# Sample-attention steps at other k steps of a projection, and a split cache load

**Profiler page.** The page is one execution under the profiler, slowest core; times in us unless marked ns, Lnnn a source line. Parts: engine busy times, 40 slices in busy tenths (PEclk is TensorE's granted clock), DMA queues, the critical chain, the costliest instruction groups (busy, mean ns, idle before and its releaser), DMA issues.

```text
span 1103.0 us, 15274 instructions
## 1 busy us (share of the span) xinstructions
PE 1030.6 (93%) x5833; PEld 896.1 (81%) x5833; DVE 602.3 (55%) x1164; ACT 451.2 (41%) x762; POOL 213.2 (19%) x297
## 2 busy tenths in 40 slices
PE   6999999979999976899999898999999999999997
PEld 5889879979999965677777776887888999998884
DVE  5544222232235255888888876444778655564213
ACT  5340110120121354777677672323276655563101
POOL 2210569000000313532331113001021001100000
PEclk9999999989999968999999999999999999999998
DMA  8661024105110500000000121322311111031222
GB/s 272 175 215 44 20 83 100 39 20 153 39 39 20 172 0 1 1 1 1 1 1 2 44 110 58 112 81 98 103 39 39 41 44 46 24 153 64 95 81 81
DMA packets 64566, 74.79 MB, mean 68 GB/s; under 512 B 13665, under 2 KB 48529, under 8 KB 64494
## 3 DMA queue, kind: packets, MB, share of 16 engines
q1 hardware_dynamic: 61902, 70.75, 20.5%
q0 software_dynamic: 2496, 3.04, 0.9%
q10 hardware_dynamic: 96, 0.03, 0.0%
HBM read 62.17 MB, written 16.34 MB: 71 GB/s over the span
## 4 chain that ended last, share of the span: by engine, by line
PE 74%; DVE 12%; ACT 6%; issue 5%; DMA 2%; POOL 1%; DVEq 0%; SPq 0%; ACTq 0%; POOLq 0%
PE ps L1459 68%; PE ps L1463 6%; DVE region_w L2381 3%; DMA region_w<-in_w_in_a 2%; ACT p_hl L1301 2%; ACT region_w L1293 2%; DVE p_hl L2406 1%; DVE region_w L2507 1%; DVE region_w L2509 1%; ACT w_fm_hl L1202 0%; ACT parts L1309 0%; DVE w_fm_hl L2123 0%; DVE gated_w L2417 0%; DVE region_w L2526 0%; DMA region_w<-in_x_prompt 0%
## 5 line engine op out<-in xcount | busy, mean ns | idle before, releaser
L1459 PE MATMUL ps<-hT_hi,w_fm_hl 128*128 128x352 f32 x768 | 155.2, 331 | 1.5 <-DVE region_w L2131 1.5
L1459 PE MATMUL ps<-h1T_hi,w_c_hl 128*128 128x352 f32 x768 | 149.9, 328 | 2.6 <-DVE h1T_lo L2437 1.5
L1459 PEld LDWEIGHTS ps<-h1T_hi,w_c_hl 128*128 128x128 f32 x768 | 129.0, 190 | 4.8 <-ACT region_w L1419 1.7
L1459 PEld LDWEIGHTS ps<-hT_hi,w_fm_hl 128*128 128x128 f32 x768 | 128.8, 192 | 3.4 <-issue 3.2
L1463 PE MATMUL ps<-ident,region_w 128*128 128x128 f32 (+1 forms) x696 | 108.1, 281 | 12.5 <-ACT region_w L1293 6.9
L1463 PEld LDWEIGHTS ps<-ident,region_w 128*128 128x128 f32 (+1 forms) x696 | 87.0, 145 | 37.7 <-DVE p_hl L2406 6.8
L2406 DVE TENSOR_TENSOR p_hl<-ps,p_hl 128x512 fp32r<-128x512 f32 x132 | 90.9, 689 | 46.3 <-ACT p_hl L1301 45.2
L1459 PE MATMUL ps<-p_hl,v_hl 128*128 128x512 f32 x264 | 95.7, 444 | 12.2 <-DVE p_hl L2406 8.7
L1301 ACT CAST p_hl<-ps 128x512 fp32r<-128x512 f32 x132 | 77.5, 587 | 70.8 <-PE ps L1463 69.7
L1293 ACT ACTIVATE region_w<-region_w,negm 128x640 f32<-128x640 f32 (+7 forms) x128 | 94.1, 737 | 5.3 <-DVE negm L2381 4.2
L2381 DVE CUSTOM_DVE_ANT_0 region_w<-ps,region_w 128x640 f32<-128x640 f32 (+7 forms) x128 | 88.5, 700 | 5.3 <-PE ps L1459 4.8
(11 more groups left out here) (341 smaller groups left out, 1804.1 us busy)
## 6 DMA issues: line engine op xcount, KB each, us to landing
region_w<-in_x_prompt SPq DMA_DIRECT2D x16, 512.0 KB, 4.0
region_w<-in_w_in_c SPq DMA_DIRECT2D x16, 512.0 KB, 3.9
region_w<-in_w_in_a SPq DMA_DIRECT2D x12, 512.0 KB, 3.9
rel_rows_dram<-rel_line_dram SPq DMA_DIRECT2D x8, 576.0 KB, 13.3
region_y<-in_w_in_a SPq DMA_DIRECT2D x8, 512.0 KB, 5.7
region_y<-in_cache_nsa SPq DMA_DIRECT2D x16, 256.0 KB, 2.9
region_w<-rel_rows_dram SPq DMA_DIRECT2D x16, 256.0 KB, 5.3
region_w<-in_w_out_a SPq DMA_DIRECT2D x2, 2048.0 KB, 7.5
```

The lines of the kernel that those rows point to most:

```text
L1459: return nc.tensor.matmul(out, l, r, start=start, stop=stop, skip_group_check=True)
```

**Starting point.**

| | before |
|---|---|
| median of 3 runs | 1105.69 us |
| the profiled execution | 1104.79 us |
| its span in the trace | 1103.0 us |
| TensorE matmul busy | 1030.6 us (93%) |
| VectorE busy | 602.3 us (55%) |
| ScalarE busy | 451.2 us (41%) |
| the chain that ended last | PE 74%, DVE 12%, ACT 6%, issue 5%, DMA 2% |
| mean granted TensorE clock | 0.977 of full speed |

**Computes.**

```python
proj = jnp.einsum('btd,de->bte', h, w_in)                    # h is 1056 x 1024 with the samples
q, kv6, g_logit, z_nsa, u, v, z_g = jnp.split(proj, idx, axis=-1)
past = cache_nsa[a][page_table].reshape(dec_b, past_len, 4, NSA_KV_HEADS, HEAD_DIM)
full = jnp.concatenate([past_kv, new_rows], axis=1)          # samples only
kc = jnp.einsum('bngd,de->bnge', jnp.mean(fb[:, :, :, 0] + pe, axis=2), w_cmp[0])   # vc likewise
o_c = softmax(q kc + bias) vc ; o_s = softmax(q k_s + bias) v_s ; o_w = softmax(q k_w + bias) v_w
o = g[0] * oc + g[1] * osl + g[2] * ow                       # then times silu(z_nsa)
```

**Modification.** The table of steps gets new places: the same 26 steps in the same order, most at a later k step, some in the next chunk. The copies that lay out the queries of the samples (`sample_queries`) run on VectorE ahead of taking out step w1 of half 1 instead of ahead of step m. The load of the caches is split in two functions; for half 0 the pages are issued behind the weights of chunk 8 as before, and the windows behind the weights of chunk 9. In the kernel before, `pages` and `wins` were loaded by one function at both places.

```diff
-SAMPLES = [("p0", 1, 4, 0), ("p1", 1, 4, 2), ("a", 1, 4, 4), ("w0", 1, 4, 6), ("w1", 1, 5, 0), ("m", 1, 5, 2), ("c", 1, 5, 4),
-           ("ss", 1, 5, 6), ("sw", 1, 6, 0), ("ts", 1, 6, 3), ("tw", 1, 6, 4), ("v", 1, 6, 6), ("r", 1, 7, 0),
-           ("p0", 0, 8, 2), ("p1", 0, 8, 4), ("a", 0, 8, 6), ("w0", 0, 9, 0), ("w1", 0, 9, 2), ("m", 0, 9, 4), ("c", 0, 9, 6),
-           ("ss", 0, 10, 0), ("sw", 0, 10, 2), ("ts", 0, 10, 5), ("tw", 0, 10, 6), ("v", 0, 11, 0), ("r", 0, 11, 3)]
+SAMPLES = [("p0", 1, 4, 2), ("p1", 1, 4, 3), ("a", 1, 4, 5), ("w0", 1, 4, 7), ("w1", 1, 5, 3), ("m", 1, 5, 4), ("c", 1, 5, 6),
+           ("ss", 1, 6, 2), ("sw", 1, 6, 4), ("ts", 1, 7, 1), ("tw", 1, 7, 2), ("v", 1, 7, 4), ("r", 1, 7, 6),
+           ("p0", 0, 8, 6), ("p1", 0, 8, 7), ("a", 0, 9, 2), ("w0", 0, 9, 3), ("w1", 0, 9, 4), ("m", 0, 9, 5), ("c", 0, 9, 7),
+           ("ss", 0, 10, 2), ("sw", 0, 10, 4), ("ts", 0, 11, 1), ("tw", 0, 11, 2), ("v", 0, 11, 4), ("r", 0, 11, 6)]
...
-            def load_cache(f):
+            def load_pages(f):
...
+
+            def load_wins(f):
                 for s in range(HALF):
...
                 if n == 1:
-                    load_cache(1)
+                    load_pages(1)
+                    load_wins(1)
                 if n == 8:
-                    load_cache(0)
+                    load_pages(0)
+                if n == 9:
+                    load_wins(0)
...
-                if (name, f) == ("m", 1):
+                if (name, f) == ("w1", 1):
                     sample_queries()
```

**Effect.** New time over old: 0.9958, so close to no change.

| | before | after |
|---|---|---|
| median | 1105.11 us (15 runs, 1102.63 to 1107.15) | 1100.14 us (15 runs, 1097.40 to 1104.87) |
| the profiled execution | 1104.79 us | 1097.40 us |
| its span | 1103.0 us | 1095.6 us |
| TensorE matmul busy | 1030.6 us | 1027.7 us |
| last silu of the projection starts at | 382.15 us | 374.47 us |

The ratio is 0.9958, 95% interval 0.9944 to 0.9972: 4.6 us less (0.0042 x 1105.1), with 5.0 us between the medians. The traced execution of the changed kernel is the fastest of its 15, so its trace flatters the change by some 2.7 us (1100.14 - 1097.40).

A forecast was written before the change was run, and what follows sets the result against it. In chunks 4 to 11 TensorE was taken to set the time, stalled by VectorE's program order. 7.7 + 3.2 - 0.3 - 2.4 = 8.2 us less gave 1097.5 us, 80% range 1094.5 to 1101.5.

The forecast's parts named there:

- The clock behind the long waits: Granted clock, mean 0.54 and 0.75 over 6 us after the two long waits: some 3.2 us more come back.
- Step c: At k step 6 of chunk 5 it still follows the query copies: an estimated 0.3 us of wait added.
- Step v: At k step 4 of chunks 7 and 11 it needs the copies of ts and tw: about 1.2 us wait each.
- The pages: Second half's pages come nearer to the weights of chunk 9, but land with 2 to 4 us to spare.
- A reading of the trace that was off: Chunk 11, kernel before: VectorE reaches the next sample copy at 318.59, when TensorE is past k step 4.
- 7.7 us of waits: Chunks 4 to 11: four TensorE waits of 3.1, 2.9, 1.2 and 0.5 us removed, 7.7 in all.
- forecast 8.2: Whole kernel: sum of the terms, 8.2 us less, all on the path.
- the later stages only shift: Stages behind the projection: they only move forward, with the work itself unchanged; no size of their own.

**Why the direction was right and the gain smaller than forecast.**

**The main cause.** The kernel became 4.6 us faster (ratio 0.9958) since TensorE no longer waits in chunks 4 to 6 of the projection for results of the sample steps that VectorE takes out only behind its split of the next chunk's weights, which ends 6 to 7 us into a chunk, and that ScalarE in part works on after that. Before, TensorE waited 1.2, 2.9 and 3.1 us in chunks 4, 5 and 6, and 0.5 us in chunk 11; after, none of these is left. The steps come in two halves, the first in chunks 4 to 7 and the second in chunks 8 to 11. With the first half's steps alone back at their old places the kernel took 1106.7 us, against 1100.1 us for the changed kernel and 1105.1 us for the one before, so none of the gain comes without the new places of that half. With one of its steps alone put back (c, which compresses the means of the pages, in chunk 5 at k step 4 instead of 6), one wait of 2.8 us returned and the time rose to 1104.0 us.

**The clock behind the long waits: right in kind, too small in size.** I had counted 3.2 us of low clock as removed with them. After the change the stretch from 226 to 232 us ran at 1.00 (2.4 GHz) where it had been at 0.54, and with c put back it was at 0.50 (1.2 GHz) again. But the count rested on two stretches of 6 us, of which the first ended before the low clock did, and took 1.1 us off as lying under the waits. Stretches that hold all of the low clock of the kernel before (length, busy us of each engine, clock, DMA share, GB/s) are:

```profile
226.00:234.00 8.00, 7.16 (x30) 6.66 (x34) 1.34 (x11) 0.00 (x0) 0.00 (x0) 0.57 0.01 2
246.00:252.00 6.00, 5.74 (x28) 5.61 (x29) 1.75 (x7) 1.40 (x3) 0.00 (x0) 0.72 0.00 0
```

That is 3.4 + 1.7 = 5.1 us of full speed. The clock was still at 1.00 until 226.5 and until 247.0, and the waits ended at 226.84 and 246.26, so only 0.2 us of it lay under a wait: 4.9 us came back and not 3.2. The Trainium skill, "TensorE: Matmul & The Clock Gate", section "What's actually happening", says that half rate is the default state and that activity lifts it; these rows agree.

**Step c: a small miss.** I forecast 0.3 us of wait for it at its new place, k step 6 of chunk 5; there is none.

**Step v: the term that cost most.** This step multiplies the probabilities with the values. I counted 1.2 us of wait for it in each of chunks 7 and 11, 2.4 in all, and said that the clock stays at full speed behind waits so short, since it had done so behind the one of 1.2 us. The waits were 1.4 us each, and in both traces of the changed kernel the clock behind the first fell to 0.76 over 7 us, 1.7 us of full speed. That is 2.8 + 1.7 = 4.5 us in each trace and not 2.4. With v one k step later and nothing else changed the kernel took 1095.6 us instead of 1100.1, which is also 4.5 us (the 95% intervals of the two ratios to the kernel before, 0.9894 to 0.9929 and 0.9940 to 0.9975, lie apart, but leave some 2.7 us either way).

**The pages: a miss that was small in time.** I expected the pages and the weights of chunk 9 to land with 2 to 4 us to spare. There was nothing to spare: one trace of the changed kernel waits 0.6 us for a page, the other 0.4 us for those weights. I had looked at the megabytes, but what holds the weights up most is SyncE, which takes 8.4 us to read eight page numbers and issue eight transfers ahead of them. The weights also land more slowly there, in 4.5 to 6.25 us against a median of 3.8 to 3.9 for such loads. With the numbers read ahead of SyncE's wait for the last step of the first half the issue took 5.2 us and both waits went, for a median of 1099.3 us, which is within the uncertainty of 1100.1. The Trainium skill, "DMA: Bandwidth & Descriptors", section "Issuing engines are not separate DMA queues", calls the time to initiate a transfer usually small against the transfer; here 1.0 us of issue a page stands against 3.0 us to landing, and the sum of eight is what a later load waits for.

**A reading of the trace that was off.** I wrote that in chunk 11 of the kernel before TensorE is past k step 4 when VectorE reaches the next sample copy (318.59 us). There it was at the end of k step 2, as step v stood ahead of k step 0 and the step after it, ahead of k step 3, ran at 319.77. No term of the sum rested on it.

**The account, and what was luck in it.** Between the first trace of the changed kernel and that of the kernel before, the measured terms are 7.7 us of waits and 4.9 us of low clock gone, and 2.8 us of waits and 1.7 us of low clock at v and 0.6 us for a page come: 7.5 us less. The last silu of the projection starts 7.7 us earlier, so the account closes to 0.2 us. That this is near the forecast 8.2 is in part luck: the low clock that went was 1.7 us more than forecast, v and the page cost 2.7 us more, and step c 0.3 us less.

**What stays open.** The medians are only 5.0 us apart, as that trace is of the fastest of 15 executions, 2.7 us below their median. Where the usual execution loses these 2.7 us was not traced. In the second trace of the changed kernel 1.7 us went to a low clock at 28 to 36 us, ahead of the change; the trace with the first half's old places has the same there (0.59 and 0.98 over 4 us each), so it does not come from the new places. Whether the later stages only shift, as forecast, also differs: from the last silu to the end took 720.9 us before and 721.1 and 721.0 us in the two traces of the changed kernel, but 722.7 to 722.8 us in the three of kernels with v later, the page numbers read ahead, or both. Whether the executions near 1104 us have low clock behind both waits of v isn't known. The place of the query copies and the split load were never undone under the new places of the first half, so their own share, if any, is not known.

**What to carry to other kernels.**

When a fixed-rate engine takes detours whose results come back through another engine's queue, find the moment in each period at which that engine becomes free, and put the consumers behind it with a margin of a whole step: here it is 6.2 us into a chunk of 11.7 us (8 k steps of 1.46 us, sample steps not counted), and step v one k step too early in two chunks gave back about as much as the change gained in all. Count a wait of TensorE with the low clock that may follow it: here 1.7 us of full speed behind a wait of 1.4 us in some cases, and up to 3.4 us behind one of 2.9 us. And count the issue of loads on their queue, not only their bytes, as soon as a load that is needed soon stands behind a row of them with addresses read at run time.

**What the runs showed of the hardware.**

- The granted clock fell behind waits shorter than I had allowed for: 1.4 us (0.76 over the next 7.0 us) and 1.9 us (0.76 over 7.0 us), besides those of 2.8 us (0.50 over a 6 us stretch) and more. It did not fall behind one of 1.2 us. Whether it falls behind a wait of 1.4 us differs from wait to wait in one kernel: in both traces of the changed kernel it fell in chunk 7 and not in chunk 11, and with c put back it fell in chunk 11 and not in chunk 7. The depth differs too: a wait of 2.8 us ahead of step c was followed by low clock worth 3 us of full speed or more with c alone put back, and by 1.7 us (0.88 over 224 to 238 us) with all of the first half's old places. The same section of the Trainium skill's "TensorE: Matmul & The Clock Gate" says that the stretches over which the clock's monitor looks at the engine run free and don't start anew with a kernel; that would fit, but no run here separates it from other reasons.
- A page's transfer whose address is read at run time took SyncE about 1.0 us to issue, one with the number read ahead 0.65 us (5.2 / 8), one with a fixed address 0.5 us.
- The weights of chunk 9, issued right behind the pages and ahead of the windows, took 4.5 to 6.25 us to land, against a median of 3.8 to 3.9 us for the twelve such loads of a trace.
